# Order of GpSimd's work in the last step of an attention pass: map products, table, chunk request

**Profiler page.** How to read it: one execution, slowest core, us unless ns; L and a number is a source line. 1 busy time by engine, 2 the same in 40 slices (tenths; PEclk the granted TensorE clock), 3 DMA queues, 4 the chain that set the end, 5 groups by cost and what they waited for, 6 DMA issues and landing times.

```text
span 3064.8 us, 57265 instructions; the slowest of 8 cores (3042.6 to 3064.8 us)
## 1 busy us (share of the span) xinstructions
PE 2927.7 (96%) x20248; PEld 1457.0 (48%) x20248; DVE 1331.2 (43%) x2464; ACT 1391.8 (45%) x1805; POOL 220.5 (7%) x299
## 2 busy tenths in 40 slices
PE   5798999999999949999999999999999999999998
PEld 2344555555555524555555555544444444444443
DVE  5747555555555446343434343465103130212116
ACT  3355666666666635666666666744000000000013
POOL 1000001000010201101001010000000000000000
PEclk8899999999999979999999999999999999999999
DMA  9643665757564621352223131523852616263535
GB/s 200 170 87 83 144 126 134 146 131 143 135 133 94 115 56 39 56 114 51 65 40 76 39 76 30 111 101 132 144 105 42 111 28 124 42 110 55 96 97 165
DMA packets 68237, 302.49 MB, mean 99 GB/s; under 512 B 15232, under 2 KB 15360, under 8 KB 46976
## 3 DMA queue, kind: packets, MB, share of 16 engines
q0 software_dynamic: 29952, 161.76, 32.1%
q1 hardware_dynamic: 38016, 137.07, 13.9%
HBM read 438.49 MB, written 22.05 MB: 150 GB/s over the span
## 4 chain that ended last, share of the span: by engine, by line
PE 87%; DMA 5%; DVE 3%; issue 2%; ACT 2%; SPq 1%; POOL 1%; DVEq 0%; ACTq 0%; POOLq 0%
PE ps L553 19%; PE ps L393 16%; PE ps L420 14%; PE ps L417 13%; PE ps L572 10%; PE ps L378 9%; DMA rows<-x_rows 2%; PE ps L512 2%; PE ps L517 2%; DMA wq<-w_in 1%; PE ps L423 1%; DMA kvb<-bs 1%; DMA stage<-r_s 1%; SPq L1366 0%; SPq L1365 0%
## 5 line engine op out<-in xcount | busy, mean ns | idle before, releaser
L709 ACT ACTIVATE eb<-ps 128x1024 bf16<-128x1024 f32 x1024 | 990.8, 1022 | 271.1 <-PE ps L378 270.2
L1051 DVE TENSOR_TENSOR oacc<-ps,oacc 128x387 f32<-128x387 f32 x720 | 326.7, 509 | 606.9 <-PE ps L393 605.2
L393 PEld LDWEIGHTS ps<-kvb,eb 128*128 128x128 bf16 x8192 | 466.6, 98 | 226.6 <-issue 224.5
L393 PE MATMUL ps<-kvb,eb 128*128 128x129 bf16 x8192 | 559.0, 221 | 8.1 <-DVE oacc L1051 4.5
L378 PE MATMUL ps<-qt,kvb 64*128 64x512 bf16 x2048 | 312.6, 382 | 11.0 <-ACT eb L709 10.4
L792 ACT ACTIVATE sgt<-ps 128x512 f32<-128x512 f32 x44 | 26.3, 597 | 496.9 <-PE ps L553 496.9
L420 PE MATMUL ps<-wk,xc 128*128 128x512 bf16 x1024 | 241.2, 379 | 0.0
L417 PE MATMUL ps<-xc,rows 128*128 128x512 bf16 x1024 | 241.2, 379 | 0.0
L417 PE MATMUL ps<-xc,wk 128*128 128x512 bf16 x960 | 228.4, 381 | 0.0
L420 PE MATMUL ps<-wv,xc 128*128 128x512 bf16 x960 | 226.8, 379 | 0.0
L605 ACT ACTIVATE krope<-ps 128x512 f32<-128x512 f32 x144 | 85.8, 597 | 199.1 <-PE ps L417 123.4
(11 more groups left out here) (247 smaller groups left out, 3026.9 us busy)
## 6 DMA issues: line engine op xcount, KB each, us to landing
rows<-x_rows SPq DMA_DIRECT2D x62, 1024.0 KB, 8.4
xc<-x_t POOLq DMA_DIRECT2D x120, 512.0 KB, 13.1
oacc<-w_down POOLq DMA_DIRECT2D x8, 2048.0 KB, 24.5
tabr<-w_gu POOLq DMA_DIRECT2D x15, 1024.0 KB, 8.8
krope<-w_gu POOLq DMA_DIRECT2D x15, 1024.0 KB, 8.7
eb<-w_gu POOLq DMA_DIRECT2D x14, 1024.0 KB, 8.6
oacc<-x_rows SPq DMA_DIRECT2D x8, 1024.0 KB, 6.8
x_s<-oacc SPq DMA_DIRECT2D x8, 1024.0 KB, 4.7
```

The costliest lines, as they stand in the source:

```text
L393: ins = e.matmul(ps[:, b, c:c + 129], eb[:, B % 2, i, a * 128:(a + 1) * 128], vb[:, s % 2, 2 * half + i, h, 0:129], start=first and a % 3 ...
L709: e.activation(eb[:, B % 2, i, :], ps[:, 2 * i:2 * i + 2, :].rearrange("p a b -> p (a b)"), AF.Exp, scale=0.125).then_inc(s_ex, 1)
L1051: e.tensor_tensor(dst, ps[:, 4 + i, 0:w], dst, ALU.add).then_inc(s_oa, 1)
```

**Old kernel.**

| | us |
|---|---|
| median of 3 runs | 3087.07 (3075.13 to 3095.77) |
| profiled execution, time | 3066.36 |
| its span, slowest core (core 3) | 3064.8 |
| spans of the 8 cores | 3042.6 to 3064.8 |
| PE busy | 2927.7 (96%) |
| ACT busy | 1391.8 (45%) |
| DVE busy | 1331.2 (43%) |
| POOL busy | 220.5 (7%) |

**Reference program.**

```python
def one_block(q_blk):
    s = jnp.einsum('bhiqd,bhikd->bhiqk', q_blk, k,
                   preferred_element_type=jnp.float32) * scale
    p = jax.nn.softmax(s, axis=-1)
    w = p[:, :, 0] - lam * p[:, :, 1]
    return jnp.einsum('bhqk,bhkd->bhqd', w.astype(v.dtype), v)
...
q, k, v, gu, gv = jnp.split(proj, splits, axis=-1)
q = _apply_rope(q.reshape(B, S, 2 * N_DIFF_HEADS, DIFF_HEAD_DIM), cos, sin)
k = _apply_rope(k.reshape(B, S, 2 * N_DIFF_HEADS, DIFF_HEAD_DIM), cos, sin)
attn_out = _diff_attention(q, k, v, lam, lambda_init, subln_g[l])
```

**Modification.** In step 15 GpSimd first does the map products of units 0 and 1, then the table of chunk 17, and then asks for the x chunk 17; the map products of units 2 to 7 follow, as before. Before, the order was: chunk 17, table, map products 0 to 7. All other steps keep their order.

```diff
@@ -1252,11 +1252,16 @@
+            if s == 15:
+                map1(0, s * 8)
+                map1(1, s * 8 + 1)
+                tables(n)
             if n < NSTEP:
                 e.wait_ge(s_pg, chunk_group("V", n - 2, 3) + 1)
                 for j in range(4):
                     piece(xbuf[n % 2], xT_d[n % 16], j).then_inc(s_xp[n % 2][j], 16)
-                tables(n)
+                if s != 15:
+                    tables(n)
...
             if s in (15, 31):
-                for u in range(8):
+                for u in range(2 if s == 15 else 0, 8):
                     map1(s // 16 * 8 + u, s * 8 + u)
```

**Outcome.** The kernel now needs 0.97% less time.

| | before | after |
|---|---|---|
| median of 8 runs, us | 3094.28 | 3065.03 |
| ratio of the times, 95% interval | | 0.9903 (0.9882 to 0.9924) |
| profiled execution, time, us | 3066.36 | 3070.29 |
| its span (slowest core 3), us | 3064.8 | 3068.7 |
| PE busy in it, us | 2927.7 (96%) | 2930.6 (95%) |

The changed kernel is about 30 us faster (0.0097 x 3094.28).

The account below looks back on a forecast made before the run. The prediction took TensorE to bound the kernel (96% busy), though not where the change acts. Core 5's 27 us of idle time and 5 us of clock made a gain of 32 us, giving 3055 us, with a range of 3040 to 3073 us.

Parts of the forecast that it names:

- That TensorE's stall was a matter of order: Last step of pass one: GpSimd's product waits behind the table; putting it first removes TensorE's 33.9 us wait on core 3.
- The stall of the profiled core: Core 3, last step of pass one: TensorE's 33.9 us wait behind ScalarE's eviction of bank 7 disappears.
- The size: Whole kernel: gains about core 5's 32 us, from 27 us of idle time and 5 us of clock.
- the term for the clock: Behind the stall: the clock stays up, worth about 6 us of busy time on core 3 and 5 on core 5.
- the two stretches that the forecast counted: Core 3 behind the stall: 17.58 us at clock 0.75 and 22.52 us at 0.93, costing about 6 us of busy time.
- Which core ends last: End of the kernel: core 3 gains 40 us, core 5 gains 32 us and then sets the end.
- The delayed chunk: X chunk: asked for at about 1090 us, lands in some 13 us at 1103 to 1105, first read at 1113.
- The stage rows: GpSimd's table: with four pieces fewer ahead, the rows land at about 1090 us, near when map product 2 is wanted.
- The absolute time: Whole kernel: 3055 us, 8 times in 10 between 3040 and 3073 us.
- The prediction's way to no gain at all: Rows at 1101 us, chunk at 1131, TensorE waits 9 us twice; if rows slip further and clock falls twice, 3092 us.

**Why the prediction was right, and which term was too large.**

The words of this part: a product is GpSimd's scaling of one unit's second map (`map1`); the table is its rotary table of the next chunk, for which it needs stage rows that SyncE loads; the chunk is the x chunk 17 that it asks for by DMA; the query filler is the group of queries that TensorE computes beside each of the step's 8 units, and its length is taken from its first to its last weight load.

- **That TensorE's stall was a matter of order.** The prediction said that VectorE, ScalarE and TensorE all waited behind GpSimd, whose first map product sat behind a table that needed stage rows still on their way, and that the product first would take this wait away. That is the main cause, and it was shown: with the two products alone ahead of the table, and the chunk asked for as early as before, the kernel took 0.9912 of its time (0.9897 to 0.9927), where the whole change gave 0.9904 (0.9890 to 0.9919) on the same chip. The last step's query filler shrank from a median of 110.5 us over the cores (before, on the other chip) to 81.7 with the products alone and to 80.5 with the whole change.
- **The stall of the profiled core.** Forecast as 33.9 us that leave core 3; TensorE's wait for the eviction is gone from its trace, and its only wait in the step is 4.7 us for exponentials, which it had before too.
- **The size.** Forecast 32 us, as 27 of idle time and 5 of clock on core 5; measured 0.9903, 30 us. On core 5 the query filler went from 110.8 to 81.5 us, 29.3 in all: 27.3 of TensorE's wait and 2.0 of busy time, so that the term for the clock was too large, 5 where 2.0 was measured. On core 3 the sum was 33.9 plus 6, and 37.6 was measured (117.4 to 79.8), 33.9 of wait and 3.7 of busy time. What failed is that the clock's whole shortfall behind the stall was put down to the stall. Part of it comes behind TensorE's short waits for exponentials, 4.7 us in all on either core, and the change leaves those where they were: on core 5 the clock was 0.66 and 0.67 in the 5 us behind them before, and 0.70 and 0.66 after. On core 3 the second of the two stretches that the forecast counted ran at 0.93 before, and the one at nearly the same place in the step ran at 0.93 after as well.
- **Which core ends last.** Forecast: core 3 gains 40 us, and core 5 then sets the end. This step failed: in the profiled execution core 3 still ended last (3068.7 us) and core 5 ended first (3038.1), and in the six executions that the ratio uses the last core was 3, 3, 0, 5, 7 and 1. The kernel's gain is that of no single core. It came near the forecast because core 5's 29.3 us lies in the middle of the eight cores' gains (23 to 38 us, median 29); that the forecast went by this core was luck.
- **The delayed chunk.** Forecast: asked for some 29 us into the step instead of 2, landing in some 13 us once it has the queue to itself, wanted 52 us into the step. Measured: asked for 25.7 us into the step (1129.88 - 1104.14), landing in 11.8 us at the median, and first read at 1155.81, 51.7 us into it. With its last piece issued by 1132 us and the median landing it had some 12 us to spare, and no wait for it appears.
- **The stage rows.** Forecast to land about 29 us into the step, near the time of product 2; the table ran 22.5 us into it on core 3, 6 us earlier than forecast, and TensorE did not wait there. Some 4 of these 6 us are loads issued ahead of the step's start. That the rows land sooner when the chunk is asked for behind the table was shown by the kernel with that change alone: from one table to the next 27.7 to 29.4 us, where the kernel before has 38.3 to 43.0. By itself this took the time to 0.9953 (0.9936 to 0.9971), with a stall of 20.4 us left on its slowest core.
- **The absolute time.** Forecast 3055 us, measured 3065.03, inside the range. The forecast took 3087.07 us as its base, the median of 3 runs; over 8 runs the kernel before has 3094.28. The difference forecast (32 us against 30) was closer than the time.

The prediction's way to no gain at all had the stage rows land as late as before and the chunk land late as well. The first was met in the kernel with the products alone ahead, and cost almost nothing: on its slowest core VectorE's longest wait for product 2 was 8.1 us and TensorE's 2.1, over the eight cores at most 3.7, where the forecast had reckoned with 9. The two did not come together in any run: the rows were that late only where the chunk was asked for ahead of them.

What stays open: how much the chunk's later place is worth beside the products. The ratios 0.9904 and 0.9912 lie within each other's intervals. But on that chip the whole change took 3033.77 to 3036.63 us in four executions and the products alone 3037.12 to 3038.92 in the four that their ratio uses, which speaks for some 2 us, and the filler's 80.5 against 81.7 us at the median for about 1. Whether one product ahead of the table would do was not run. Why the first profile of the changed kernel came 43 us late into the last step on core 3 is traced only in part: 19 us to slower row loads (14.6 us to landing against 6.6), and not to what slowed them.

**What to carry to other kernels.**

Where one engine serves two customers in a fixed order, put first what another engine is waiting for now, and last what waits for a transfer: here a wait of 36.0 us for a transfer became the wait of three more engines. Follow such a chain of waits down to its first link; the 33.9 us of TensorE named ScalarE, and the cause was three engines away. And compare the stretch that was changed, core by core, before comparing spans: here two profiled spans said +4 us, the ratio -30, and the step itself -29 on the median core.

**What the runs showed of the hardware.**

Small transfers of SyncE's queue were slowed by large ones of GpSimd's. With eight pieces of 512 KB issued by GpSimd in the first 4 us, the nine stage transfers took 40 us from the first issue to the table, and SyncE's own issues grew from 0.6 us to 5.55, 8.65 and 5.89; here is its queue in the kernel before, as a timeline:

```profile
1064.54 0.59 SPq L1365 DMA_DIRECT2D stage<-cos_s  x1
1065.17 5.55 SPq L1366 DMA_DIRECT2D stage<-sin_s  x1
1070.77 8.65 SPq L1365 DMA_DIRECT2D stage<-cos_s  x1
1079.46 5.89 SPq L1366 DMA_DIRECT2D stage<-sin_s  x1
1085.39 0.47 SPq L1367 DMA_DIRECT2D stage<-r_s  x1
```

With four pieces ahead it took 27 us on the same core after the change, and SyncE's three long issues 3.80, 7.88 and 1.14 us. The Trainium skill states, on the page "DMA: Bandwidth & Descriptors", section "Issuing engines are not separate DMA queues", that transfers started by different engines run on the same 16 DMA engines and interleave. This case's traces agree, with the 13 us that core 5's stage rows gained when only the chunk's place was changed.

The granted clock fell to 0.50 while TensorE was idle before the change (1080 to 1104 us of core 3), the lower of its two levels, and its mean from the first to the last query load was 0.83; without the stall it was 0.98. On core 3 this was worth 3.7 us of busy time, a ninth of the stall itself, and on core 5 2.0 us beside a stall of 27.3, as there the clock fell behind waits of 2.2 and 2.5 us as well, before the change and after it.
